# Order of the opening loads: token rows first, three weight parts issued between the first tiles

### Which function is being tuned?

```python
h = rmsnorm(x, g_pre_mix[0])            # x: 2048 prompt tokens and 64 sample tokens a core, 1024 wide
proj = h @ gla_w_in[0]                  # 1024 x 3088: q 512, k 512, v 1024, r 1024, gl 16
gk = log_sigmoid(gl @ gla_w_gate_up + b_gate) / 16
o, state = gla_chunked(q, k, v, gk, h0) # linear attention with a decaying state, chunks of 64 tokens
m = (rmsnorm(o, g_head) * silu(r)) @ gla_w_out
x = x + rmsnorm(m, g_post_mix[0])
...                                     # MLP, then the S5 layer and its MLP
```

### Which lines change?

In SyncE's program the loads of positions 1 to 4 are issued one after another, ahead of the gate bias and the two scan masks. In GpSimd's program the three large parts of `gla_w_in` are issued no longer at the start but after the reciprocal roots of positions 2, 3 and 4. In VectorE's program the negation of the gate bias moves from position 2 to position 5. Nothing that is computed or moved changes.

```diff
--- before.py
+++ after.py
@@ -340,13 +340,11 @@
     load_x(0)
     sp.dma_start(out=m.ident[:], in_=T["ident_bf"]).then_inc(s.const_in, 16)
     sp.dma_start(out=m.gpre[:], in_=bc_rows(T["g_pre_mix"][0:1, :])).then_inc(s.const_in, 16)
-    load_x(1)
+    for p in range(1, 5):
+        load_x(p)
     sp.dma_start(out=m.nbg[:, :], in_=T["gla_b_gate"].rearrange("o (h p) -> p (o h)", p=128), allow_slow_non_contiguous=True).then_inc(s.gate_in, 16)
-    load_x(2)
-    load_x(3)
     sp.dma_start(out=m.m01s, in_=T["m01s"]).then_inc(s.gate_in, 16)
     sp.dma_start(out=m.m01[:, :], in_=T["m01p"][:, 0:512]).then_inc(s.gate_in, 16)
-    load_x(4)
     load_x(5)
     sp.dma_start(out=m.maskT[:, :], in_=T["maskT_p"]).then_inc(s.const2_in, 16)
     sp.dma_start(out=m.maskTs, in_=T["maskT_s"]).then_inc(s.const2_in, 16)
@@ -818,7 +816,7 @@
     for p in range(1, 6):
         prenorm(p)
         hT_copy(p - 1)
-        if p == 2:
+        if p == 5:
             dve.wait_ge(s.gate_in, 16 * 3)
             dve.tensor_scalar(out=m.nbg[:, :], in0=m.nbg[:, :], scalar1=-1.0, scalar2=None, op0=ALU.mult).then_inc(s.setup, 1)
 
@@ -906,9 +904,6 @@
 def gla_pool(pool, T, m, s, bar):
     pool.dma_start(out=m.win[:, :, 3072:3088], in_=T["gla_w_in"][0][:, 3072:3088].rearrange("(c p) n -> p c n", p=128)).then_inc(s.win_gl, 16)
     pool.dma_start(out=m.wg[:, :], in_=T["gla_w_gate_up"][0]).then_inc(s.win_gl, 16)
-    pool.dma_start(out=m.win[:, :, 0:1024], in_=T["gla_w_in"][0][:, 0:1024].rearrange("(c p) n -> p c n", p=128)).then_inc(s.win_qk, 16)
-    pool.dma_start(out=m.win[:, :, 1024:2048], in_=T["gla_w_in"][0][:, 1024:2048].rearrange("(c p) n -> p c n", p=128)).then_inc(s.win_v, 16)
-    pool.dma_start(out=m.win[:, :, 2048:3072], in_=T["gla_w_in"][0][:, 2048:3072].rearrange("(c p) n -> p c n", p=128)).then_inc(s.win_r, 16)
 
     def head_gain(t):
         n, sr, p = (64, m.srS, 0) if t == "S" else (128, m.sr[t % 2], t + 1)
@@ -963,7 +958,14 @@
                                in1=f[b % 2][:, :, t % 4, :].rearrange("p h (o x) -> p h o x", x=1).broadcast_to([128, H, 2, 64]), op=ALU.mult).then_inc(s.kq, 1)
 
     pool.wait_ge(s.setup, 1)
-    for p in range(10):
+    for p in range(3):
+        rstd_pre(p)
+    pool.dma_start(out=m.win[:, :, 0:1024], in_=T["gla_w_in"][0][:, 0:1024].rearrange("(c p) n -> p c n", p=128)).then_inc(s.win_qk, 16)
+    rstd_pre(3)
+    pool.dma_start(out=m.win[:, :, 1024:2048], in_=T["gla_w_in"][0][:, 1024:2048].rearrange("(c p) n -> p c n", p=128)).then_inc(s.win_v, 16)
+    rstd_pre(4)
+    pool.dma_start(out=m.win[:, :, 2048:3072], in_=T["gla_w_in"][0][:, 2048:3072].rearrange("(c p) n -> p c n", p=128)).then_inc(s.win_r, 16)
+    for p in range(5, 10):
         rstd_pre(p)
     pool.wait_ge(s.win_r, 16)
     pool.dma_start(out=m.wout[:, :, :], in_=w_chunks(T["gla_w_out"][0], 0, 8)).then_inc(s.wout_in, 16)
```

### What did one profiled run look like?

How to read it: one execution, slowest core, us unless ns; L and a number is a source line. 1 busy time by engine, 2 the same in 40 slices (tenths; PEclk the granted TensorE clock), 3 DMA queues, 4 the chain that set the end, 5 groups by cost and what they waited for, 6 DMA issues and landing times.

```text
span 1939.3 us, 28842 instructions; the slowest of 8 cores (1924.3 to 1939.3 us)
## 1 busy us (share of the span) xinstructions
PE 1639.4 (85%) x9472; PEld 820.3 (42%) x9472; DVE 869.3 (45%) x1151; ACT 794.2 (41%) x1563; POOL 740.4 (38%) x688
## 2 busy tenths in 40 slices
PE   2778787984469989999997397889999999999996
PEld 1334343442234434444443145544444544445443
DVE  3464545443420456665246146765561134432235
ACT  3255444342446243224453254433346532233453
POOL 2064545563307777666634103354551000000034
PEclk9788889987579989999999698779999999999998
DMA  9732322334651333424245757644633212212145
GB/s 191 162 88 98 99 82 94 110 120 123 165 118 30 67 71 86 78 56 87 66 153 169 178 168 142 174 115 119 164 115 82 41 25 44 42 25 44 22 152 174
DMA packets 102830, 200.70 MB, mean 103 GB/s; under 512 B 9936, under 2 KB 54112, under 8 KB 102688
## 3 DMA queue, kind: packets, MB, share of 16 engines
q1 hardware_dynamic: 67744, 146.25, 24.3%
q0 software_dynamic: 33712, 48.29, 16.8%
q10 hardware_dynamic: 1232, 4.33, 0.6%
HBM read 189.58 MB, written 57.54 MB: 127 GB/s over the span
## 4 chain that ended last, share of the span: by engine, by line
PE 70%; DVE 10%; DMA 6%; ACT 5%; issue 5%; POOL 1%; SPq 1%; POOLq 0%; ACTq 0%; DVEq 0%
PE psd_m L1464 24%; PE psu_m L1444 21%; PE ring_g L447 5%; PE ring_g L513 4%; PE big_s L1963 4%; PE ring_g L436 3%; PE big_s L1830 2%; DMA win_s<-s_w_in 1%; DMA xt_m<-xa_p 1%; DMA S_g<-xp 1%; DVE hn_m L2229 1%; DMA tab_dr<-qar_m 1%; DVE hn_m L1540 1%; DVE mt_s L2222 1%; DVE S_g L808 1%
## 5 line engine op out<-in xcount | busy, mean ns | idle before, releaser
L1464 PE MATMUL psd_m<-wd_m,aT_m 128*128 128x512 bf16 (+1 forms) x2176 | 481.2, 382 | 15.4 <-DVE facc_m L1566 11.1
L1444 PE MATMUL psu_m<-hT_m,wu_m 128*128 128x424 bf16 (+4 forms) x2560 | 474.5, 347 | 15.3 <-ACT ar_m L1502 15.0
L1566 DVE TENSOR_TENSOR facc_m<-psd_m,facc_m 128x1024 f32<-128x1024 f32 (+1 forms) x204 | 249.5, 1224 | 503.7 <-PE psd_m L1464 503.5
L1502 ACT ACTIVATE ar_m<-psu_m 128x424 bf16<-128x424 f32 (+4 forms) x320 | 166.0, 521 | 489.3 <-PE psu_m L1444 485.9
L1444 PEld LDWEIGHTS psu_m<-hT_m,wu_m 128*128 128x128 bf16 x2560 | 250.3, 99 | 236.8 <-issue 36.1
L1464 PEld LDWEIGHTS psd_m<-wd_m,aT_m 128*128 128x128 bf16 (+1 forms) x2176 | 212.7, 99 | 279.1 <-issue 61.2
L1493 ACT ACTIVATE aT_m<-ar_m 128x424 bf16<-128x424 bf16 (+4 forms) x320 | 168.2, 546 | 1.5 <-ACT qar_m L1265 1.5
L1610 POOL TENSOR_TENSOR facc_m<-facc_m,xt_m 128x1024 f32<-128x1024 f32 (+1 forms) x34 | 79.9, 2351 | 148.0 <-DVE facc_m L1556 148.0
L447 PE MATMUL ring_g<-win_g,hT_g 128*128 128x512 bf16 x512 | 116.8, 381 | 0.1
L1576 POOL DMA_DIRECT2D wu_m<-w_up x32 | 24.8, 777 | 232.2 <-PE psu_m L1444 186.2
L1217 POOL TENSOR_TENSOR qar_m<-qar_m 128x512 bf16<-128x512 f32 x64 | 83.6, 1307 | 44.4 <-DMA xb_dr<-qar_m 22.3
(11 more groups left out here) (329 smaller groups left out, 2298.3 us busy)
## 6 DMA issues: line engine op xcount, KB each, us to landing
wu_m<-w_up POOLq DMA_DIRECT2D x32, 512.0 KB, 9.0
xt_m<-xa_p SPq DMA_DIRECT2D x32, 512.0 KB, 5.0
wd_m<-w_down POOLq DMA_DIRECT2D x16, 1024.0 KB, 9.9
xr_g<-xp SPq DMA_DIRECT2D x18, 512.0 KB, 3.5
S_g<-sg SPq DMA_DIRECT2D x16, 512.0 KB, 4.3
glas<-S_g SPq DMA_DIRECT2D x16, 512.0 KB, 3.9
xa_p<-xr_g SPq DMA_DIRECT2D x16, 512.0 KB, 2.8
xb_p<-facc_m SPq DMA_DIRECT2D x16, 512.0 KB, 3.0
```

Of the source, the lines that this page charges most:

```text
L1444: ins = pe.matmul(m.psu[k % 2][:, 0:n], lhsT=m.wu[w % 2][:, kc, f % 4 * 128:(f % 4 + 1) * 128], rhs=m.hT[:, kc, t0:t0 + n], start=(kc == 0 ...
L1464: ins = pe.matmul(m.psd[kd % 2][0:n, half * 512:(half + 1) * 512], lhsT=a_rows(m, b, bi, f, i), rhs=m.wd[(b + f // 4) % 2][:, f % 4, half ...
L1502: act.activation(out=m.ar[k % 2][:, 0:n], in_=m.psu[k % 2][:, 0:n], func=AF.Relu).then_inc(s.relu, 1)
L1566: dve.tensor_tensor(out=m.facc[0:n, i, :], in0=m.psd[kd % 2][0:n, :], in1=m.facc[0:n, i, :], op=ALU.add).then_inc(s.f, 1)
```

### How long did it take before?

| what | value |
|---|---|
| time, median of 3 runs | 1947.48 us (1945.28 to 2084.12) |
| profiled execution, its own time | 1940.88 us |
| its span on the slowest core (core 1) | 1939.3 us |
| spans of the 8 cores | 1924.3 to 1939.3 us |
| busy: PE, DVE, ACT, POOL | 1639.4 (85%), 869.3 (45%), 794.2 (41%), 740.4 (38%) us |
| chain that ended last | PE 70%, DVE 10%, DMA 6%, ACT 5%, issue 5% |

### What was predicted before the run?

The prediction took the arrival of token rows to bound the kernel where the change acts. Position 4's transposes end 12 us sooner, less 1 to 2 us for masks and the fifth position: 1947 less 11 is 1936 us, range 1926 to 1947.

### Faster or slower?

Change in run time: -0.64%.

The changed kernel took 1935.10 us (median of 8 runs, 1928.68 to 2022.42) against 1946.84 us for the kernel before, measured beside it. The ratio is 0.9936 with a 95% interval of 0.9915 to 0.9956, so 12.5 us faster, between 8.6 and 16.5. The median and the top of the range take in runs in which one die was disturbed; the ratio leaves those out. The profiled execution took 1935.99 us, with a span of 1934.4 us on its slowest core; the spans of the 8 cores run from 1904.9 to 1934.4 us.

What follows compares the result with a forecast made beforehand.

Steps and rivals of the forecast that it cites:

- What bounds the opening: In the opening, arrival of token rows sets the pace; position 4's load takes 21.36 us, landing at 28.9.
- The sharing of the engines: In the first 30 us two queues share 16 DMA engines almost evenly: weights 45.4%, rows, gains and masks 44.8%.
- The masks and position 5: Gates can begin once position 4's transposes end; positions 1 to 4 go ahead of the masks.
- The terms of the sum: Position 4 lands near 14 us, not 29; at 2.8 us a position its transposes end near 22, 12 us sooner.
- What was taken off: 1 to 2 us off the 12 us, for masks and the fifth position arriving while weights flow.
- The 11 us of the sum: Net gain for the whole kernel: 1947 less 11 is 1936 us, which is 0.6%.
- The slack of the weights: Weights keep their slack: the r part still lands near 70 us, and r begins at 83 instead of 95.4.
- The strongest way to slower: Rows paced by their own queue, weights landing 12 us later, output weights delaying first output projection: 1955 us; no separate chance given.

### Why was the prediction right, and where it was not?

**The main cause.** The kernel became 12.5 us faster (0.9936, interval 0.9915 to 0.9956) because the three weight parts no longer share the DMA engines with the first token rows and the small loads among them. Moving the weights alone, with the old order of the rows, gave 0.9912 (0.9877 to 0.9947) and an attention start of 101.1 us, against 102.2 with the full change and 112.9 before (means over the 8 cores, as all starts here that name no core). The new row order and the negation with the weights left at the start gave 1.0014 (0.9997 to 1.0030); the negation of the gate bias moved alone gave 1.0009 (0.9987 to 1.0031).

**What bounds the opening: right.** The prediction named the arrival of token rows. Before the change ScalarE sat idle 8.71 us for position 4 on core 1, and 7.28 us on core 0. After it, the same square waited 1.29 us on core 1, and for TensorE.

**The sharing of the engines: right, but not the whole.** The prediction had the two queues share the 16 engines about evenly and the rows gain what the weights give up. From 10 to 20 us on core 0 the queue of the weights sent 704 packets before the change and the queue of the rows 721, at 64.7% and 35.9% of the engines' time. With the weights held back alone the rows' queue had 95.2% and moved 2.74 MB where it had moved 0.93. The Trainium skill says in "DMA: Bandwidth & Descriptors", section "Queues, rings and completion order", that each engine takes turns between the queues that have work, packet by packet. The traces agree as to the shares, most plainly where 540 packets stand against 542 (new row order, weights at the start, 20 to 30 us, core 0); the profile counts each piece as a packet, and counts over 10 us don't show how long a turn is.

What the prediction left out is that small packets waste turns. In that window the 540 weight packets took 74.2% of the engines' time and the other 542 took 21.0%, since 322 of these were of 4 bytes, nearly all of them pieces of the gate bias, at about 20 ns each where a weight packet took 221 ns. The rows behind the bias wait until its 512 pieces have had their turns. The kernel before shows it over the cores: the bias took 9.2, 9.7 and 10.0 us to land on the three cores whose position 4 was transposed earliest (33.5 to 34.6 us), and 13.7 to 16.6 us on the other five (36.3 to 40.3 us), in the same order on these five. No run moved the bias alone, so how much of the 12.5 us is saved by its faster passage is not known.

**The masks and position 5: missed.** The prediction spoke of position 4 as the gate to all that follows, and gave the credit to two things together, the weights removed and the rows put ahead of the masks. The second brings nothing here. With the new order and the weights at the start, position 4 was transposed at 25.2 us and not 37.1, yet the gates began at 42.7 us, later than the 40.2 of before: ScalarE squares position 5 ahead of the first gate, and position 5 landed at 39.7 us on core 0, the second mask at 36.9 us. What must come is everything up to position 5 and the masks, and its order among itself matters little once the weights are out of the way.

**The terms of the sum: 12 us by luck.** The prediction put the landing of position 4 near 14 us and the end of its transposes near 22 us, 12 us sooner, from core 1 alone. On core 1 position 4 landed at 16.4 us, but that did not count, since by then the loop set the pace. The transposes ended at 25.2 us, 9.3 us sooner: the loop of 2.7 us a position (predicted 2.8) starts with position 1, which landed at 11.9 us where it had come at 10.9. Core 1, however, was among the two cores whose rows had come soonest before; on core 0 the square of position 4 began 5.6 us later. Over 8 cores the step came 12.9 us sooner. So 12 was about the right number for the kernel and too high for the core that it was read from. Two errors cancelled, which was luck.

**What was taken off: about right.** The prediction took 1 to 2 us off. It gave as the reason that masks and position 5 arrive while weights flow. From 12.9 us at position 4 the gain fell to 11.5 at the gates, but for the most part for another reason: the negated bias now stands behind position 5 (the gate copy idle 3.31 us for it on core 1). With the negation put back, the gates came 3.3 us behind the transposes of position 4 and not 4.6. At the first attention matmul the gain was 10.7, and 10.1 at the last of its kind, 300 us later. The 11 us of the sum are near these; the measured total, 8.6 to 16.5 us, holds all of them.

**The slack of the weights: enough, but not kept.** The r part landed at 69.4 us on core 1 after the change and at 68.9 before, where the prediction had near 70, since the engines carry the same bytes and stay full. TensorE took it up at 88.7 us and not at 83 as predicted: on this core q and k came only 7.4 us sooner and v 6.9 us, not 12. The prediction said that the weights keep their slack. No weight was late, but the q and k part landed at 39.1 us for a use at 48.6, a slack of 9.5 us, where it had been 36.5 for 56.0, or 19.5 us; the slack of the r part fell from 26.5 to 19.3 us. The strongest way to slower that the prediction named, rows paced by their own queue and the output weights late, did not come about: on core 1 the output weights were requested at 70.0 us (76.5 before), and over 8 cores the first output projection began at 135.7 us, 10.5 us sooner than before.

### What carries over to other kernels?

A bulk load that nobody needs for 30 us, issued in the first microseconds, costs the small urgent loads their rate even from another queue; issue it behind the first steps of work, and check the landing against the first use. Before reordering the urgent loads among themselves, find the last of them that the next stage needs: bringing the rows of positions 1 to 4 forward while position 5 still gates the work moved the wait and not the end. Count packets as well as bytes: a load of 2 KB in 4-byte pieces takes as many turns beside a busy queue as four positions of rows, so the place of such a load in its queue is worth a test of its own, which was not made here. Read a step that depends on DMA on all cores, since here one core's trace was 3.6 us away from the mean.

### What did the runs show of the hardware?

With both queues full, they sent packets almost one for one: on core 0, 704 to 721 from 10 to 20 us and 489 to 492 from 20 to 30 us in the kernel before, and 706 to 711 and 540 to 542 with the new row order and the weights at the start. A weight packet, which is converted from fp32 to bf16 on the way and writes 2 KB, took 198 to 224 ns in the means of these windows and the next, a row packet of 4 KB 177 to 210 ns. So a weight packet costs about as much as one of rows; where the weights' queue took 74.2% of the time against 21.0% for equal counts, the other queue was sending mostly small packets.

The rows' landing depended on more than bandwidth: on core 0 of the kernel before, positions 2 and 3, requested at 3.7 and 4.3 us, landed at 23.1 and 26.0 us; requested half a microsecond sooner, ahead of the gate bias of 4-byte pieces, with the same weights in flight, they landed at 15.4 and 18.2. The counts speak for the bias: 462 of the 721 packets that this queue sent from 10 to 20 us in the kernel before were of 4 bytes, beside 431 weight packets. On core 1 390 of them had gone before 10 us, beside only 16 weight packets, and there the two positions landed at 14.9 and 19.0 us. A run with the bias alone moved was not made.

Cores running the same program in step got different TensorE clocks. After the change the first 16 matmuls of v took 3.61 us on four cores and 6.15 to 6.39 on the other four. TensorE in the stretches ahead of these matmuls and at their start (they began at 76.1 us on core 0 and 78.9 us on core 1):

Core 0:

```profile
25.00:48.00 23.00, 8.36 (x41) 3.51 (x39) 13.82 (x21) 13.06 (x25) 3.03 (x5) 1.00 1.07 166
72.00:76.00 4.00, 3.09 (x9) 0.78 (x7) 0.00 (x0) 1.27 (x3) 0.96 (x1) 0.71 1.03 334
76.00:79.00 3.00, 2.86 (x14) 1.51 (x15) 0.00 (x0) 3.00 (x5) 0.00 (x0) 1.00 0.97 196
```

Core 1:

```profile
25.00:48.00 23.00, 6.83 (x37) 2.81 (x36) 13.53 (x21) 12.78 (x25) 3.45 (x5) 0.75 1.06 166
72.00:76.00 4.00, 4.00 (x16) 1.55 (x16) 0.42 (x1) 0.58 (x1) 0.00 (x0) 0.50 0.57 64
76.00:79.00 3.00, 2.19 (x6) 0.57 (x6) 0.00 (x0) 1.82 (x4) 0.00 (x0) 0.50 0.97 228
```

The columns are the stretch and its length, the busy us of TensorE, its weight loads, VectorE, ScalarE and GpSimd, then the granted clock, the DMA engines' busy share and GB/s. A clock of 1.00 is 2.4 GHz and 0.50 is 1.2 GHz. The cores with 3.61 us began attention at 99.5 to 100.7 us, the others at 103.5 to 105.0, a spread of about a third of the gain. In the kernel before, five cores had 3.61 us and three 6.1 to 6.2. What decides which core gets which clock, the runs don't show.
